# The reciprocal of a group's softmax sums ahead of the wait for its value product

### Which function is being tuned?

```python
p = softmax(concatenate([s_win, s_ctx], -1))      # mixer 1 adds a sink column
o = einsum('bhcqij,bicjhd->bcqhd', p_win, v_r) + einsum('bhcqk,bkhd->bcqhd', p_ctx, vc)
```

### What was edited?

In the VectorE program the reciprocal of a group moves ahead of the wait for the group's last value product, and gets a wait of its own for the group's fourth exponential, whose row sum is the last one it reads. The waits on `s_rc` (the reciprocal's own completion) and on the buffer of the result stay where they were. VectorE had no wait on `s_ex` before.

```diff
                 elif st[0] == "norm":
                     _, l, x, g = st
                     n_g += 1
+                    w.wait_ge(s_ex, n_ex_at[x + 3])
+                    e.reciprocal(out=rcp[:], in_=sums[:, x % 16:x % 16 + 4]).then_inc(s_rc, 1)
                     w.wait_ge(s_pv, n_pv_at[x + 3])
-                    e.reciprocal(out=rcp[:], in_=sums[:, x % 16:x % 16 + 4]).then_inc(s_rc, 1)
                     back = 1 if l == 0 else 2
                     if g - back in turned_at:
                         w.wait_ge(*turned_at[g - back])
```

### Where does the old version spend its time?

How to read it: one execution, slowest core, us unless ns; L and a number is a source line. 1 busy time by engine, 2 the same in 40 slices (tenths; PEclk the granted TensorE clock), 3 DMA queues, 4 the chain that set the end, 5 groups by cost and what they waited for, 6 DMA issues and landing times.

```text
span 3335.4 us, 62234 instructions; the slowest of 8 cores (3320.2 to 3335.4 us)
## 1 busy us (share of the span) xinstructions
PE 3103.9 (93%) x22456; PEld 1743.2 (52%) x22456; DVE 1546.4 (46%) x2765; ACT 1313.3 (39%) x2610; POOL 649.1 (19%) x1315
## 2 busy tenths in 40 slices
PE   4999999889999899999999999999788889999997
PEld 2454554576776544555544555555566664444443
DVE  2223225577777773232245222227578887322226
ACT  1210115366666564201144300125478885420127
POOL 2100001443222241000013000004453322100000
PEclk9999999899999999999999999999899999999998
DMA  9331530322322204305402413320111101431302
GB/s 186 83 61 15 87 54 13 53 45 42 55 48 43 35 3 74 61 13 89 70 17 36 79 35 64 64 48 7 30 20 19 19 14 28 76 54 24 53 10 101
DMA packets 107627, 161.07 MB, mean 48 GB/s; under 512 B 64448, under 2 KB 64704, under 8 KB 106688
## 3 DMA queue, kind: packets, MB, share of 16 engines
q0 software_dynamic: 42144, 126.50, 22.2%
q1 hardware_dynamic: 65184, 30.59, 3.5%
HBM read 262.55 MB, written 8.39 MB: 81 GB/s over the span
## 4 chain that ended last, share of the span: by engine, by line
PE 83%; DVE 5%; issue 5%; ACT 4%; DMA 2%; POOL 1%; ACTq 0%; DVEq 0%; POOLq 0%
PE psum L1173 39%; PE psum L1221 19%; PE psum L1259 4%; PE psum L1229 3%; PE psum L1347 3%; ACT work L956 3%; PE psum L1390 2%; PE psum L1266 2%; DVE nm L1107 2%; PE psum L1285 2%; PE psum L1317 1%; PE psum L1243 1%; PE psum L1326 1%; PE psum L1244 1%; DMA ring<-w_mod 1%
## 5 line engine op out<-in xcount | busy, mean ns | idle before, releaser
L1173 PE MATMUL psum<-uT,ring 128*128 128x512 bf16 (+1 forms) x6688 | 1349.3, 363 | 25.0 <-DVE uT L1029 14.8
L1173 PEld LDWEIGHTS psum<-uT,ring 128*128 128x128 bf16 x6688 | 650.7, 98 | 706.1 <-issue 38.8
L878 ACT ACTIVATE arena<-psum 128x512 f32<-128x512 f32 (+1 forms) x418 | 235.6, 564 | 1368.2 <-PE psum L1173 1366.4
L1035 DVE TENSOR_TENSOR arena<-psum,arena 128x512 bf16<-128x512 f32 (+1 forms) x418 | 271.5, 649 | 1048.7 <-ACT arena L878 1048.7
L1221 PE MATMUL psum<-arena,ring 128*128 128x512 bf16 (+1 forms) x3344 | 688.9, 362 | 0.0
L1107 DVE TENSOR_REDUCE nm<-psum 128x1 f32<-128x641 f32 (+3 forms) x544 | 421.9, 776 | 185.3 <-PE psum L1322 115.8
L1221 PEld LDWEIGHTS psum<-arena,ring 128*128 128x128 bf16 x3344 | 326.8, 98 | 340.0
L956 ACT ACTIVATE work<-psum,nm 128x641 bf16<-128x641 f32 (+3 forms) x544 | 412.4, 758 | 179.0 <-DVE nm L1107 173.4
L1052 DVE SCALAR_TENSOR_TENSOR hT<-psum,raw,hT 128x512 f32<-128x512 f32 (+1 forms) x376 | 266.9, 710 | 416.8 <-PE psum L1221 377.7
L836 POOL TENSOR_SCALAR uT<-hT,Acol,raw 128x512 bf16<-128x512 f32 (+1 forms) x202 | 191.3, 956 | 471.2 <-DVE hT L1076 470.3
L1347 PE MATMUL psum<-cst,work 128*128 128x128 bf16 x2528 | 231.1, 220 | 0.4 <-ACT work L956 0.2
(11 more groups left out here) (104 smaller groups left out, 2870.1 us busy)
## 6 DMA issues: line engine op xcount, KB each, us to landing
ring<-ffn_w_in POOLq DMA_DIRECT2D x88, 512.0 KB, 8.3
ring<-w_mod POOLq DMA_DIRECT2D x72, 512.0 KB, 7.0
ring<-ffn_w_out POOLq DMA_DIRECT2D x40, 512.0 KB, 6.8
hT<-xT SPq DMA_DIRECT2D x4, 2048.0 KB, 15.7
outT<-hT SPq DMA_DIRECT2D x16, 512.0 KB, 2.7
ring<-na_w_qk POOLq DMA_DIRECT2D x8, 512.0 KB, 5.2
arena<-ring SPq DMA_DIRECT2D x256, 16.0 KB, 1.8
work<-ring SPq DMA_DIRECT2D x256, 16.0 KB, 1.8
```

Of the source, the lines that this page charges most:

```text
L878: e.activation(out=sa[:, n_av % 2, 0:n], in_=banks[n_av % 2][:, 0:n], func=AF.Silu).then_inc(s_sa, 1)
L1035: e.tensor_tensor(out=gT[:, jl, off:off + n], in0=banks[2 + n_av % 2][:, 0:n], in1=sa[:, n_av % 2, 0:n], op=ALU.mult).then_inc(s_g, 1)
L1173: m = e.matmul(banks[bank][:, 0:w], lhsT=of(kc), rhs=uT[:, kc, off:off + w], start=(kc == 0), stop=(kc == KC - 1))
```

### How fast was the old version?

| | value |
|---|---|
| time, median of 3 runs | 3336.84 us |
| profiled execution, its own time | 3336.9 us |
| its span, slowest core | 3335.4 us |
| TensorE busy | 3103.9 us (93%) |
| VectorE busy | 1546.4 us (46%) |
| ScalarE busy | 1313.3 us (39%) |
| the chain that ended last | PE 83%, DVE 5%, issue 5%, ACT 4% |
| VectorE busy, 1000 to 1100 us (mixer 0) | 73.28 us of 100, TensorE 95.19 |
| VectorE busy, 2500 to 2600 us (mixer 1) | 79.99 us of 100, TensorE 82.56, ScalarE 81.37 |

### Faster or slower?

Change in run time: -0.39%.

The changed kernel takes 3327.47 us (median of 18 runs) against 3338.72 us for the kernel before (18 runs); the ratio is 0.9961 with a 95% interval of 0.9946 to 0.9977, or some 13 us (8 to 18) less; the two medians differ by 11.25 us.

What follows compares the result with a forecast made beforehand. TensorE was taken to bound mixer 0, and TensorE, VectorE and ScalarE together mixer 1. A third of a 20 us ceiling, about 7 us, was counted as gained, giving 3330 us, range 3316 to 3341 us.

Steps and rivals of the forecast that it cites:

- the ceiling: Both mixers: the most the change could gain, 73 of 136 groups times 0.28 us, 20 us or 0.6%.
- the share of it: Both mixers: the part of the 20 us at most that was counted as gained, a third, about 7 us.
- the stretch between a group's last value product and the next group's first: Where TensorE waits for the normalisation: 27.5 us in 36 waits in mixer 0, 18.1 us in 39 in mixer 1.
- late groups: 63 groups where VectorE comes late from its own queue: the reciprocal stays in series and nothing is gained.
- the 0.28 us: VectorE, groups where it stands idle for the value product: the multiplication starts about 0.28 us earlier (1006.02 to 1006.30).
- a fill usually keeps TensorE busy meanwhile: TensorE, where VectorE was early: a fill usually occupies it during the wait; among the reasons for counting only a third.
- row maxima that come sooner: Mixer 1, VectorE: row maxima come a little sooner, part of the about 7 us counted; no size of its own.
- 39 waits of 18.1 us: Mixer 1: TensorE's waits for the normalisation between groups, 18.1 us in total, which the change can shorten.
- The way to the other side: VectorE's queue: the added wait costs some 0.1 us in 63 late groups; with nothing gained elsewhere, about 3343 us.

### Why was the prediction right in the time, and where its steps missed?

The main cause of the measured gain: in mixer 0 the reciprocal of a group now runs while VectorE waits for the group's last value product, the multiplication starts 0.21 us sooner after that product (0.83 us before, 0.62 after), and TensorE, which waits for that multiplication before it may write the value products' PSUM bank, bank 6, again, starts the next group's first value product sooner, by 0.07 to 0.24 us at seven of nine places of a head pair. Mixer 0 went from 494.7 to 486.5 us; the only intervals from one tile's transposes to the next tile's that shortened are those with that wait in them, and they sum to 1.05 us for each of the eight head pairs. With VectorE's next work made as late again in mixer 0, by a second reciprocal behind the multiplication, the kernel still took 3328.46 us against 3337.91 us before, so it is the bank and not VectorE's queue that carries the gain.

**Right: the forecast of a small gain.** 3330 us was predicted with a range of 3316 to 3341; it is 3327.47 us, ratio 0.9961 (0.9946 to 0.9977). That the middle came so near is in part luck: the ceiling was put too high (20 us against 15) and the share of it too low (a third, against three quarters in mixer 0 and next to none in mixer 1), and the two errors offset each other.

**Right: what lies on the path.** The prediction put the gain into the stretch between a group's last value product and the next group's first. The 8.2 us that can be placed lie there, in mixer 0.

**Right: late groups gain nothing.** The prediction said that where VectorE comes late from its own queue the reciprocal stays in series. In mixer 0 the two intervals of a head pair with such a group stood still (2.17 to 2.16 us and 2.16 to 2.15 us), and fell by about 0.28 us each when the reciprocal was left out altogether. (In the kernel with a second reciprocal behind the multiplication VectorE was no longer late at the second of them, and it fell by 0.23 us as well.) The run without the reciprocal in either mixer was some 11.6 us below the changed kernel over the two mixers, 4.4 us of it in these intervals. The Trainium skill states on "PSUM — Partial Sum Buffer", section "Engine vs sequencer instructions", that the queue of VectorE is strictly first in, first out; the trace agrees as far as one late group shows it: the reciprocal starts right behind the start of the operation ahead of it in the queue, an addition (904.59 and 904.66 us), with no idle time between them.

**Mis-sized: the 0.28 us.** The prediction took the reciprocal's start to the multiplication's start as the gain of a group in which VectorE had stood idle. The multiplication moved by 0.21 us: with a wait directly ahead of it, it starts later behind the value product (0.62 us from that product's start) than the reciprocal did before (0.55 us). The ceiling over the 73 such groups (of 136) was thus some 15 us and not 20. The Trainium skill states on "VectorE: DVE Perf Modes", section "The DRAIN you can't avoid", that an instruction can read stale what the one right before it on VectorE wrote, and that a semaphore between the two removes this. Such a wait stands between the reciprocal and the multiplication before and after, and in series the two are 0.28 us apart from start to start, with the reciprocal busy for 0.18 us.

**Wrong: the share, and where it comes from.** The prediction counted a third of the ceiling, about 7 us over both mixers, because "a fill usually keeps TensorE busy meanwhile" (the fill is the projection work of the next head pair). In mixer 0 the fill did not cover the wait: 0.07 to 0.24 us were gained at seven places of a head pair, 8.2 us in the 51 groups of mixer 0 in which VectorE had stood idle, or 0.16 us each, three quarters of what the multiplication gained. What the fill does is to cap the gain. At two of the seven places the value product still starts 0.25 to 0.26 us after the multiplication's end, as before, and the gain is whole (0.21 and 0.24 us). At the other five it now starts 0.39 to 0.53 us after that end, behind the fill, and 0.07 to 0.18 us were gained; leaving the reciprocal out altogether shortened these five by no more than 0.01 us further.

**Wrong: mixer 1.** The prediction expected some gain there from row maxima that come sooner and from 39 waits of 18.1 us. Mixer 1 stayed at 369.3 and 369.6 us, and with the change in mixer 1 alone it took 369.7 us. TensorE's wait for the bank did fall, from 18.1 to 14.8 us, but its wait for the exponentials rose from 44.7 to 46.9 us, which in this view takes back two thirds of it. The 22 groups there in which VectorE had stood idle shortened one interval a head pair, by 0.15 us, or about 1 us in all, too little to show in the stage. What sets the pace is elsewhere: a second reciprocal behind the multiplication, 0.35 us more of VectorE's time per group (multiplication's end to the next row maximum, 0.38 instead of 0.03 us in the mixer 0 group where this was read), made mixer 1 7.3 us longer and mixer 0 0.6 us. So in mixer 1 VectorE's queue is on the path, most likely through the row maxima: from 2400 to 2700 us ScalarE's wait for them rose from 38.8 to 50.3 us. Moving the reciprocal takes no work out of that queue. With the reciprocal left out mixer 1 took 366.4 us, 3.2 us less than in the changed kernel; what else of that loop would have to go was not tried.

**The way to the other side did not come.** The added wait on the exponential was priced at 0.1 us in each of the 63 groups in which VectorE comes late. No row before showed that price, and the runs show no cost: the late intervals of mixer 0 are the same to 0.01 us, and in the late groups of all cores the median time from the end of VectorE's operation ahead to the reciprocal's start is the same before and after (0.03 us in mixer 0, where it is a gap; in mixer 1 the reciprocal starts 0.08 us before that end).

**Open.** The ratio's middle is 13 us, the medians differ by 11.25 us, and the two mixers account for 8. The interval reaches down to 8 us, and the parts outside the mixers differ between the cores by some us in every execution, so nothing more is claimed.

### What carries over to other kernels?

A small operation that stands behind a long wait, but needs only data that came earlier, belongs ahead of the wait; what it brings is at most the time by which its consumer then starts sooner (0.21 us here, not the 0.28 us from start to start), and only where the engine was really idle there and where the next engine waits for the result. Read both from the trace: the idle time of the small operation's own line counts the groups, and the start of the next engine's work against the end of what it waits for says whether a rival (here the fill) ends last and caps the gain. When a change acts in two stages, compare the stages' durations before the total: a run whose total looked like no gain had one stage 8 us shorter and the other 8 us longer.

### What did the runs show that I had not expected?

- From the end of the multiplication to TensorE's value product that waits for it there were 0.25 to 0.26 us in both kernels (927.19 to 927.45; 921.56 to 921.81). That is more than the reciprocal's own 0.18 us, and the change of order on VectorE left it as it was.
- The two mixers answer to the same extra work quite differently: a second reciprocal per group cost mixer 1 7.3 us in 64 groups and mixer 0 0.6 us in 72, although VectorE is busy for nearly the same share of the time, 80% in mixer 1 and 73% in mixer 0.
